# Down projection of 14 groups as seven half-token block products, with a fused mask and maximum, in a two-layer hybrid decoder step on eight cores

**Trace summary.** How to read it: one execution, slowest core, us unless ns; L and a number is a source line. 1 busy time by engine, 2 the same in 40 slices (tenths; PEclk the granted TensorE clock), 3 DMA queues, 4 the chain that set the end, 5 groups by cost and what they waited for, 6 DMA issues and landing times.

```text
span 2656.6 us, 49459 instructions; the slowest of 8 cores (2649.2 to 2656.6 us)
## 1 busy us (share of the span) xinstructions
PE 2585.2 (97%) x14690; PEld 1294.9 (49%) x14690; DVE 1385.5 (52%) x3157; ACT 1404.2 (53%) x3394; POOL 743.1 (28%) x910
## 2 busy tenths in 40 slices
PE   5799999999999999999999999999999999999998
PEld 2455444444444445454555544444444444445564
DVE  4464635454553636454546464554646465554632
ACT  4555545454554545454555555655646464555543
POOL 3334231323222131423231322324232232313321
PEclk8999999999999999999999999999999999999999
DMA  8688977574756758589655444353545334354654
GB/s 155 119 132 150 215 185 218 151 207 131 196 143 151 209 163 208 156 196 240 195 162 169 149 146 133 120 181 124 173 128 160 130 126 140 127 175 143 180 177 149
DMA packets 158304, 432.38 MB, mean 163 GB/s; under 512 B 25760, under 2 KB 57632, under 8 KB 157216
## 3 DMA queue, kind: packets, MB, share of 16 engines
q1 hardware_dynamic: 132944, 358.61, 42.1%
q0 software_dynamic: 24672, 70.53, 17.7%
q10 hardware_dynamic: 432, 0.09, 0.0%
HBM read 446.33 MB, written 78.77 MB: 198 GB/s over the span
## 4 chain that ended last, share of the span: by engine, by line
PE 89%; DVE 3%; issue 3%; POOL 2%; DMA 2%; ACT 1%; DVEq 0%; POOLq 0%; ACTq 0%; SPq 0%
PE ps_all L930 32%; PE ps_all L916 32%; PE ps_all L1107 8%; PE ps_all L982 6%; PE ps_all L970 4%; PE ps_all L1038 2%; POOL s_acc L1747 2%; PE ps_all L1025 1%; PE ps_all L1084 1%; DMA s_win<-w_in 1%; DVE s_stat L1578 1%; PE ps_all L993 1%; DMA s_wup<-w_up 1%; DMA s_vc<-cv 0%; PE ps_all L960 0%
## 5 line engine op out<-in xcount | busy, mean ns | idle before, releaser
L916 PE MATMUL ps_all<-s_x,s_wup 128*128 128x512 bf16 (+2 forms) x4608 | 1013.1, 362 | 8.2 <-DVE s_x L1468 4.6
L930 PE MATMUL ps_all<-s_aT,s_wdn 128*128 128x512 bf16 (+2 forms) x4608 | 1010.3, 362 | 6.1 <-DVE s_h L1639 5.4
L1639 DVE TENSOR_TENSOR s_h<-s_h,ps_all 128x512 f32<-128x512 f32 (+2 forms) x720 | 460.9, 643 | 891.4 <-PE ps_all L930 711.2
L1357 ACT ACTIVATE ps_all<-ps_all 128x512 f32<-128x512 f32 (+2 forms) x576 | 317.3, 551 | 733.3 <-PE ps_all L916 733.0
L930 PEld LDWEIGHTS ps_all<-s_aT,s_wdn 128*128 128x128 bf16 x4608 | 443.2, 98 | 467.1 <-issue 32.9
L916 PEld LDWEIGHTS ps_all<-s_x,s_wup 128*128 128x128 bf16 x4608 | 442.9, 98 | 464.2 <-issue 34.0
L1747 POOL TENSOR_TENSOR s_acc<-s_acc,s_sq 128x512 f32<-128x512 f32 (+2 forms) x262 | 310.8, 1186 | 289.3 <-ACT s_sq L1251 272.0
L1361 ACT ACTIVATE s_aT<-ps_all 128x512 bf16<-128x512 f32 (+2 forms) x576 | 324.0, 563 | 54.9 <-ACT ps_all L1357 3.0
L1251 ACT ACTIVATE s_sq<-s_h 128x512 f32<-128x512 f32 (+2 forms) x360 | 210.8, 593 | 205.8 <-DVE s_h L1639 119.3
L1107 PE MATMUL ps_all<-s_mix,s_wout 128*128 128x512 bf16 (+2 forms) x1152 | 239.1, 363 | 2.2 <-ACT s_wout L1225 1.6
L1747 POOL TENSOR_TENSOR s_acc<-s_sq 128x512 f32<-128x512 f32 (+2 forms) x44 | 52.1, 1183 | 613.2 <-ACT s_sq L1251 613.2
(11 more groups left out here) (162 smaller groups left out, 1826.9 us busy)
## 6 DMA issues: line engine op xcount, KB each, us to landing
s_wup<-up_bf SPq DMA_DIRECT2D x248, 512.0 KB, 4.2
s_wdn<-dn_bf SPq DMA_DIRECT2D x248, 512.0 KB, 4.8
s_wup<-w_up POOLq DMA_DIRECT2D x40, 512.0 KB, 9.9
s_wdn<-w_dn POOLq DMA_DIRECT2D x40, 512.0 KB, 10.6
s_h<-xT SPq DMA_DIRECT2D x40, 256.0 KB, 6.1
h_mid<-s_h SPq DMA_DIRECT2D x40, 256.0 KB, 11.2
s_h<-h_mid SPq DMA_DIRECT2D x40, 256.0 KB, 4.6
yT<-s_h SPq DMA_DIRECT2D x20, 512.0 KB, 3.9
```

The costliest lines, as they stand in the source:

```text
L916: r = pe.matmul(ps_t[u.bank][:, 0:g.n - g.c0], lhsT=wup_t[p % WR][:, k, (i % 2) * 128:(i % 2) * 128 + 128], rhs=x[:, k, g.c0:g.n], start=( ...
L930: r = pe.matmul(ps_t[u.bank][:, 0:g.n - g.c0], lhsT=wdn_t[p % WR][:, fc, (c % 2) * 128:(c % 2) * 128 + 128], rhs=aT_t[S // 8 % 2][:, fc, 0 ...
L1357: act.activation(out=x, in_=x, func=AF.Relu).then_inc(A_RL, 1)
L1639: dve.tensor_tensor(out=h, in0=h, in1=ps_t[u.bank][:, 0:g.n - g.c0], op=ALU.add).then_inc(FREE[u.bank], 1)
```

**Timings so far.**

| | before |
|---|---|
| median of 3 runs | 2657.78 us (2657.44 to 2657.9) |
| span of the profiled execution | 2656.6 us |
| TensorE (PE) busy | 2585.2 us, 97%, 14,690 matmuls |
| VectorE (DVE) busy | 1385.5 us, 52% |
| ScalarE (ACT) busy | 1404.2 us, 53% |
| GpSimd (POOL) busy | 743.1 us, 28% |
| up matmuls, L916 | 1013.1 us, 4,608 |
| down matmuls, L930 | 1010.3 us, 4,608 |
| mask addition L1574 and row maximum L1578 | 157.6 and 163.4 us |
| granted TensorE clock, mean over the cores | 0.990 to 0.993 |
| data moved by DMA | 432.38 MB, mean 163 GB/s |

**Reference program.**

```python
for l in range(DEPTH):                       # DEPTH = 2; hp: prompt rows, hs: sample rows
    q, k, v, u = _project(hp, ln1[l], w_in[l])          # RMSNorm, then 1024 -> 1280
    a = _prompt_attention(rope(q), rope(k), v, sinks[l])  # 128-token window
    pm = _pool_mix(u, pos_p, L, pool_w[l], pool_scale[l])
    hp = hp + einsum('bte,ed->btd', concat([a, pm]), w_out[l])   # 1024 -> 1024
    hp = hp + _mlp(hp, ln2[l], w_up[l], w_down[l])
    ...                                      # the same for hs, with cached keys
def _band_attention(q, k, v, qpos, kpos, sink):
    s = einsum('bnqkgd,bnskd->bnkgqs', q, k) * scale
    s = where(mask, s, -inf)
    m = maximum(max(s, axis=-1), sink)
    p = exp(s - m)
    ...
def _mlp(h, g, w_up, w_down):                # 1024 -> 4096 -> 1024
    a = relu(einsum('btd,df->btf', _rmsnorm(h, g), w_up))
    return einsum('btf,fd->btd', a * a, w_down)
```

**Patch.** In groups 3 to 8 and 10 to 17 the down projection of each half group's worth of hidden features (2,048 of 4,096, called `p`) is computed from 2x2 blocks: two halves of the hidden features, two halves of the outputs, two halves of the tokens. Seven products `m` of 1,024 features by 512 outputs by half of the columns take the place of eight block products. Each product has two parts `a` of two output blocks, in one PSUM bank. Five of the seven use sums or differences of activation blocks, made by VectorE in bf16 into three `s` buffers; five use sums or differences of weight blocks, which VectorE makes once per layer (around groups 2 and 9) from the fp32 weights cast by DMA, and which are stored to HBM. A product's result is added into or subtracted from one or two blocks of `h`. All weight pieces go through one ring of seven buffers in order of use. The second part of the change replaces the mask addition, the maximum and its combination with the sink by one `tensor_tensor_reduce` for each head's 256 columns, outside group 0; it leaves the negated, scaled scores in PSUM, and the exponential takes them with scale -1. The planner holds back VectorE work that is not part of the MLP when VectorE is over 4 us behind TensorE in its model.

```diff
-WR = 4
+WR = 7
 NP = 16
+SEVEN = (3, 4, 5, 6, 7, 8, 10, 11, 12, 13, 14, 15, 16, 17)
+PREP = (2, 9)
...
+SUM_OF = (1, 2, 3, 4, 6)
+SUMS_AT = (1, 3, 4, 5, 6)
+WEIGHTS_OF = (("sum", 3), ("sum", 0), ("raw", 2), ("raw", 4), ("sum", 1), ("sum", 4), ("sum", 2))
...
+    def last_add(self, g, c):
+        if not g.seven:
+            return ("dn", 32 * g.i + 24 + c)
+        return ("pm", 2 * g.i + 1, 4, c // 2) if c < 4 else ("pm", 2 * g.i + 1, 6, c // 2 - 2)
...
+        for o in range(4 * self.ng):
+            g = self.groups[o // 4]
+            if o % 4 == 0:
+                self.flush(g.i)
+            step = 16 / 30 if g.seven else 0.5
+            self.slot = 8 * o - 8 if o % 2 == 0 else 16 * (o // 2) - 8 + (18 if g.seven else 16) * step
+            mine = len(self.pend)
+            for j in range(8):
+                self.unit(("up", 8 * o + j), step)
+                if g.seven and o % 2:
+                    self.beside_up(o // 2, j, step)
+                else:
+                    while len(self.pend) > mine * (7 - j) // 8:
+                        self.product_or_dn(step)
+                    if o == 0:
+                        self.slot += step
+            if not g.seven:
+                self.pend = [("dn", 8 * o + c) for c in range(8)]
+            elif o % 2:
+                self.pend = [("pm", o // 2, m, a) for m in range(2, 7) for a in range(2)]
+        while self.pend:
+            self.product_or_dn(step)
...
+    def unit(self, st, step):
+        self.put(st)
+        self.fill(self.slot)
+        self.slot += step
+    def product_or_dn(self, step):
+        st = self.pend.pop(0)
+        if step is None:
+            self.put(st)
+        else:
+            self.unit(st, step)
+        if st[0] == "pm" and st[2:] == (2, 1):
+            self.put(("sm", st[1], 4, 0))
+    def beside_up(self, p, j, step):
+        if j == 0:
+            self.put(("sm", p, 0, 0))
+        if j in (1, 3):
+            self.unit(("pm", p, 0, j // 2), step)
+        if j == 5:
+            self.unit(("pm", p, 1, 0), step)
+        if j == 6:
+            self.put(("sm", p, 1, 0))
+        if j == 7:
+            self.put(("sm", p, 1, 1))
+            self.put(("sm", p, 2, 0))
+            self.unit(("pm", p, 1, 1), step)
...
-    wup_t = sbn("wup", WR, [128, 8, 256], BF16)
-    wdn_t = sbn("wdn", WR, [128, 8, 256], BF16)
+    w_t = sbn("w", WR, [128, 8, 256], BF16)
+    s_t = sbn("s", 3, [128, 8, 256], BF16)
...
+        def product(p, m, a):
+            g = groups[p // 2]
+            u, w = use["pm", p, m, a][0], width(g)
+            landed(pe, ("s", p, m, a))
+            if a == 0 and m in (0, 5):
+                for i in (6, 7):
+                    free(use["up", 16 * p + (8 if m else 0) + i][0])
+            if a == 0 and m in SUM_OF:
+                pe.wait_ge(V_SUM, 6 * plan.nth_seven[p] + (2 if m == 2 else SUMS_AT[SUM_OF.index(m)]))
+            claim(u)
+            if m in SUM_OF:
+                x = s_t[(5 * plan.nth_seven[p] + SUM_OF.index(m)) % 3][:, :, 0:w]
+            else:
+                x = aT_t[0][:, :, 0:w] if m == 0 else aT_t[1][:, :, w:2 * w]
+            for c in range(2):
+                for k in range(8):
+                    if m == 2 and a == c == 0 and k == 6:
+                        pe.wait_ge(V_SUM, 6 * plan.nth_seven[p] + 3)
+                    r = pe.matmul(ps_t[u.bank][:, c * w:(c + 1) * w], lhsT=weights(("s", p, m, a))[:, k, c * 128:(c + 1) * 128],
+                                  rhs=x[:, k, :], start=(k == 0), stop=(k == 7))
             r.then_inc(FULL[u.bank], 1)
...
-                                       bias=sT[:, 16 + hh:17 + hh], scale=SCALE, accum_out=sT[:, 24 + hh:25 + hh])
+                                       bias=sT[:, 16 + hh:17 + hh], scale=-1.0 if t.g.i else SCALE, accum_out=sT[:, 24 + hh:25 + hh])
...
-            if i == 0 and U >= 16:
-                filled(use["dn", U - 9][0])
+            p = U // 16 - 1
+            if i == 0 and p >= 0:
+                if groups[p // 2].seven:
+                    filled(use["pm", p, 5 if U // 8 % 2 else 0, 1][0])
+                    act.wait_ge(V_SUM, 6 * plan.nth_seven[p] + (6 if U // 8 % 2 else 5))
+                else:
+                    filled(use["dn", U - 9][0])
...
-            mask = masks_t[:, t.mask, :].unsqueeze(1).to_broadcast([128, 2, 256])
-            for u in us:
+            for kv, u in enumerate(us):
                 filled(u)
                 if t.g.i:
-                    x = ps_t[u.bank].rearrange("p (c k) -> p c k", c=2)
-                    dve.tensor_tensor(out=x, in0=x, in1=mask, op=ALU.add).then_inc(V_MSK, 1)
-            for kv, u in enumerate(us):
-                if t.g.i:
-                    dve.wait_ge(V_MSK, 2 * (n - early_scores) + 1 + kv)
-                dve.tensor_reduce(out=sT[:, c0:c0 + 4].rearrange("p (c k) -> p k c", k=2)[:, kv], in_=ps_t[u.bank].rearrange("p (c k) -> p c k", c=2),
-                                  axis=AX.X, op=ALU.max).then_inc(V_MAX, 1)
-            dve.wait_ge(V_MAX, 2 * n + 2)
-            dve.scalar_tensor_tensor(out=sT[:, 16 + c0:20 + c0], in0=sT[:, c0:c0 + 4], scalar=-SCALE, in1=negsink, op0=ALU.mult, op1=ALU.min).then_inc(V_NEG, 1)
+                    for c2 in range(2):
+                        hh = c0 + 2 * c2 + kv
+                        x = ps_t[u.bank][:, c2 * 256:(c2 + 1) * 256]
+                        r = dve.tensor_tensor_reduce(out=x, in0=x, in1=masks_t[:, t.mask, :], scale=-SCALE, scalar=negsink[:, hh - c0:hh - c0 + 1],
+                                                     op0=ALU.add, op1=ALU.min, accum_out=sT[:, 16 + hh:17 + hh])
+                else:
+                    dve.tensor_reduce(out=sT[:, c0:c0 + 4].rearrange("p (c k) -> p k c", k=2)[:, kv], in_=ps_t[u.bank].rearrange("p (c k) -> p c k", c=2),
+                                      axis=AX.X, op=ALU.max).then_inc(V_MAX, 1)
+            if t.g.i:
+                r.then_inc(V_NEG, 1)
+            else:
+                dve.wait_ge(V_MAX, 2 * n + 2)
+                dve.scalar_tensor_tensor(out=sT[:, 16 + c0:20 + c0], in0=sT[:, c0:c0 + 4], scalar=-SCALE, in1=negsink, op0=ALU.mult, op1=ALU.min).then_inc(V_NEG, 1)
             dve.wait_ge(V_NEG, n + 1)
             dve.tensor_tensor(out=sT[:, 32 + c0:36 + c0], in0=sink, in1=sT[:, 16 + c0:20 + c0], op=ALU.add).then_inc(V_SNK, 1)
...
+        def add_product(p, m, a):
+            g = groups[p // 2]
+            u, w = use["pm", p, m, a][0], width(g)
+            filled(u)
+            x = ps_t[u.bank][:, 0:2 * w].rearrange("p (c t) -> p c t", c=2)
+            early, late = slice(g.c0, g.c0 + w), slice(g.c0 + w, g.c0 + 2 * w)
+            def into(c, t, op):
+                y = h_t[g.slot][:, c:c + 2, t]
+                return dve.tensor_tensor(out=y, in0=y, in1=x, op=op)
+            if m in (2, 3):
+                y = h_t[g.slot][:].rearrange("p (d c) t -> p d c t", d=2)[:, :, 2 * a:2 * a + 2, late if m == 2 else early]
+                r = dve.tensor_tensor(out=y, in0=y, in1=x.unsqueeze(1).to_broadcast([128, 2, 2, w]), op=ALU.add)
+            elif m == 0:
+                into(2 * a, early, ALU.add)
+                r = into(2 * a, late, ALU.subtract)
+            elif m == 1:
+                r = into(2 * a, late, ALU.subtract)
+            elif m == 4:
+                into(4 + 2 * a, early, ALU.add)
+                r = into(2 * a, late, ALU.add)
+            elif m == 5:
+                into(4 + 2 * a, late, ALU.add)
+                r = into(4 + 2 * a, early, ALU.subtract)
+            else:
+                r = into(4 + 2 * a, early, ALU.subtract)
+            r.then_inc(FREE[u.bank], 1)
+        def activation_sum(p, k, part):
+            g = groups[p // 2]
+            w = width(g)
+            before = plan.sum_before(p, k, 3)
+            if before and part == 0:
+                filled(use[before][0])
+            if k == 0 and p == plan.sevens[0]:
+                prep_kept(dve, 0)
+            if k == 0 and g.l == 1 and groups[p // 2 - 1].i == PREP[1] and p % 2 == 0:
+                prep_kept(dve, 1)
+            u = use["up", 16 * p + (7 if k == 0 else 13 if k == 1 and part == 0 else 15)][0]
+            dve.wait_ge(FREE[u.bank], u.k + 1)
+            ks = slice(0, 8) if k != 1 else slice(0, 6) if part == 0 else slice(6, 8)
+            b11, b12 = aT_t[0][:, ks, 0:w], aT_t[0][:, ks, w:2 * w]
+            b21, b22 = aT_t[1][:, ks, 0:w], aT_t[1][:, ks, w:2 * w]
+            x, y, op = ((b11, b12, ALU.add), (b12, b22, ALU.subtract), (b21, b11, ALU.subtract), (b11, b22, ALU.add), (b21, b22, ALU.add))[k]
+            out = s_t[(5 * plan.nth_seven[p] + k) % 3][:, ks, 0:w]
+            dve.tensor_tensor(out=out, in0=x, in1=y, op=op).then_inc(V_SUM, 1)
+        def weight_sums(l, i):
+            n = 8 * l + i // 2
+            dve.wait_ge(D_PL[i % 2], 16 * (n + 1))
+            if n:
+                dve.wait_ge(D_PO[i % 2], 16 * n)
+            a21, a11, a22, a12 = [prep_q(i)[:, j] for j in range(4)]
```

(123 more changed lines are left out.)

196 lines of the change are left out of this document (98 added, 98 removed).

**Estimate beforehand.** The prediction took TensorE to bound the kernel where the change acts. From 2,657.44 us it took off about 23 us for the products and added 11 us for new waits, giving 2,646 us, range 2,626 to 2,680.

**Effect.** New time over old: 1.0576, so slower.

The changed kernel takes 2,816.48 us against 2,657.44 us before, a ratio of 1.0576 with a 95% interval of 1.0551 to 1.0600: 5.8% slower.

A forecast was written before the change was run, and what follows sets the result against it.

The forecast's parts named there:

- TensorE bounds the kernel, and seven half-width products save little, 23 us and not 99: Down projection: 224 half-width matmuls replace 128 per half group, saving about 23 us over 28 half groups, not 99.
- The mask and maximum instruction is off the path and saves perhaps 135 us of VectorE time: Attention scores on VectorE: one instruction at about 0.42 us per 256-column piece saves perhaps 135 us, off the path.
- VectorE rises to between 1,610 and 1,790 us, mostly hidden: More passes, activation sums and 66 to 110 us of weight sums bring VectorE to 61 to 68% of the span.
- Eleven microseconds for new waits, in the first weight sums and at the product banks: Allowance of 11 us for new waits at the first weight sums and the two PSUM banks of the products.
- More weight pieces per half group are fine at the later DMA share: Weight traffic rises from 16 to 22 pieces per half group, claimed fine at the later DMA share of 0.43.
- The way to the other side: the weight sums starve TensorE in group 2 and around the layer change, at 2,687 us: Weight sums cost 10 us, VectorE holding product banks 1.5 us in each of 28 half groups; chance of slower 0.23.

**Why the prediction was wrong.**

It forecast 2,646 us, 0.4% faster; the kernel takes 2,816 us, 5.8% slower. The main cause is the DMA time of the weight sums. The weights are loaded for them from fp32 with a cast, and the sums are stored again, in group 2 and in groups 9 and 10. These transfers fill the DMA engines (in group 2 a share of 1.00 against 0.73 before), and what TensorE needs comes late. In group 2 of the changed kernel it stands for 50 us, 41 of them for VectorE, which itself stands 62 us for the sums' loads. With the making of the sums left out the kernel took 2,677.8 us. With only their transfers put back, with no additions and no wait of a store on its load or of a load on a store, it took 2,764.9 us, and there TensorE stood in group 2 for 42 us for ordinary weight pieces that landed late. So the transfers alone are 87 of the 157 us (2,814.8 - 2,657.4). By group, from the first weight load of its up projection to that of the next, on the slowest core (us):

| groups | before | changed | no sums | transfers only, no loop | transfers only, in the loop |
|---|---|---|---|---|---|
| 2 | 153.1 | 217.2 | 155.2 | 205.6 | 194.3 |
| 3 | 152.6 | 152.4 | 148.8 | 159.8 | 168.3 |
| 6 to 8 | 407.1 | 427.6 | 427.7 | 427.1 | 427.1 |
| 9 and 10 | 280.4 | 341.9 | 280.9 | 309.8 | 334.1 |
| 12 | 153.1 | 150.6 | 150.3 | 150.5 | 150.3 |

In the last column each load waits for the store before it in its buffer, and each store for its load, as in the changed kernel, but VectorE adds nothing.

Step by step:

- *TensorE bounds the kernel, and seven half-width products save little, 23 us and not 99.* The sign was right; the reason, a fixed cost of about 24 ns beside the columns of each matmul, was not. It came from busy time over count, 236 ns for 512 columns and 131 for 256, and that quotient counts the overlap between runs of different lines twice. From start to start a down matmul of 512 columns adds 216 ns and a product matmul of 256 columns 109 ns, which leaves 2 ns beside the columns (2 x 109 - 216). By these distances a half group of 512 columns falls from 27.7 to 24.4 us. A steady group, all its work included, fell from 153.1 to 147.8 us of TensorE's busy time, 2.7 us per half group where 0.86 was forecast. That the busy time of the whole kernel fell by 23.1 us, just the number forecast, is luck: the products saved more, and the granted clock, 0.968 on the slowest core against 0.992 before, took part of it back. Without the making of the sums, with the same 17,378 matmuls and a clock of 0.983, the fall is 48 us. Of its 5.3 us the steady group keeps 2.5, as TensorE now stands idle for 2.8 us of it.
- *The mask and maximum instruction is off the path and saves perhaps 135 us of VectorE time.* Off the path was right: alone in the kernel before it gives a ratio of 1.0022, no gain. The saving was too large: the instruction takes 485 ns and a further 139 ns to read out its result, where 0.42 us was assumed, and VectorE's busy time fell by 97 us.
- *VectorE rises to between 1,610 and 1,790 us, mostly hidden.* It is 1,645 us, and mostly hidden: of the 3 us of a steady group, 1.4 us are waits for VectorE.
- *Eleven microseconds for new waits, in the first weight sums and at the product banks.* This is the step that failed. The prediction had both numbers, 16.8 MB read and 10.5 MB written in a stretch with a DMA share of 0.84 (0.73 in group 2 itself), and turned neither into DMA time. The runs give it: the sums' transfers take 96 us of all 16 engines inside group 2, beside 111 us that are needed anyway, in a group that lasted 153 us. The 54 us that exceed it have nowhere to go, and with the transfers alone the group is 52 us longer than before. An estimate from the kernel before would have shown nearly half of it: its group 2 moved 29.2 MB at a share of 0.73 of 153 us, 112 us of DMA time or 3.8 us per MB. At that price the 16.6 MB that the sums add there come to 64 us, where the engines were idle for 41 us: 23 us too much in this group alone. The rest is that the sums' transfers cost more per MB, 5.8 us. The same transfers in groups 9 and 10 add 29 us, and 11 us fall into group 3. The other place of the 11 us, the banks of the products, cost little: TensorE waited 6.5 us in all for VectorE to empty them.
- *What the loop adds.* With the loads and stores in their closed loop of two buffers, GpSimd waiting for stores and SyncE for loads, but without additions, the kernel took 2,789.1 us, 24 more than with the same transfers and no loop. These 24 us lie in groups 9 and 10 (334.1 against 309.8); groups 2 and 3 together are 3 us shorter. With VectorE's additions too it is the changed kernel, 26 more. So VectorE's 115 us of idle time ahead of the additions, its largest new wait, was the smaller part of the cause. When it was taken away, other waits on the same full DMA engines took its place: in group 2 with the transfers alone, TensorE stood 42 us for late weight pieces (29.1 + 6.9 + 6.3).
- *More weight pieces per half group are fine at the later DMA share.* True in layer 1's steady groups: the share rose from 0.46 to 0.61 in group 12, with no wait for a piece. Not true at the end of layer 0, where the layer 1 conversions run too: in the kernel without the sums the share rose from 0.75 and 0.83 in groups 6 and 7 to 0.83 and 0.95, TensorE waited 18 us for late pieces in groups 6 to 8, its granted clock there fell to 0.96 or 0.97, and these groups are 21 us longer than before. Groups 16 and 17 are 8 us longer (247.1 against 239.1), which was not followed up. So even the kernel without the sums is 21 us slower than the one before.
- *The way to the other side: the weight sums starve TensorE in group 2 and around the layer change, at 2,687 us.* The starving by the sums is the mechanism that came, with a price of 10 us where 137 us were measured. Its other half, VectorE holding the product banks for 1.5 us in each of 28 half groups, did not come: the 6.5 us above are all of it.

The granted clock made it worse. In group 2 of the changed kernel it was 0.88, and the same 810 matmuls took 167.2 us of busy time instead of 152.8.

**What to carry to other kernels.**

Before adding transfers to a stretch, turn them into DMA time: queue share times length of the stretch, plus the added pieces at what pieces of the same kind and row length take there. If the sum exceeded the stretch, as here, the stretch grew by about the difference, whoever waited. Take the share from a kernel in which it is below 1, as a full share gives back only the length of the stretch. What one matmul adds is read from start to start in a timeline; where lines take turns, a line's busy time over its count is too high, 236 against 216 ns here. A saving in matmul columns must also pay for its preparation; here 48 us of TensorE time cost 137 us of making block sums once per layer. An engine's largest new wait need not be the main cause: taking away VectorE's 115 us alone won 26 us of 157.

**What the runs showed of the hardware.**

The sums' transfers were dear for their size: in group 2 they moved 16.6 MB (44.13 - 27.52) in 16,794 packets, about 1 KB each, and took 96 us of all 16 engines. The ordinary traffic of that group, 27.5 MB in 9,829 packets, took 111 us. So a MB cost 5.8 us against 4.0 us, with the casts of both among them. By queue, the casting loads that GpSimd issues are the dearer part: they add 61 us for 7.9 MB (7.7 us per MB, against 6.5 for that queue's ordinary casting pieces), and the stores on SyncE's queue 35 us for 8.7 MB (4.0 against 3.0). What the shorter rows and what the cast costs was not tried one by one.

In the trace, one instruction with an accumulated result is two records on VectorE, and the second, for a single column, takes 139 ns of the 624.
